# Interleaving the prompt projection with attention, and finer steps of the feed-forward generator, in a two-layer hybrid trunk

**Profile.** How to read it: one execution, slowest core, us unless ns; L and a number is a source line. 1 busy time by engine, 2 the same in 40 slices (tenths; PEclk the granted TensorE clock), 3 DMA queues, 4 the chain that set the end, 5 groups by cost and what they waited for, 6 DMA issues and landing times.

```text
span 10149.0 us, 107267 instructions; the slowest of 8 cores (10096.9 to 10149.0 us)
## 1 busy us (share of the span) xinstructions
PE 5629.2 (55%) x31676; PEld 2691.3 (27%) x31676; DVE 3067.8 (30%) x6990; ACT 3863.5 (38%) x8321; POOL 675.7 (7%) x871
## 2 busy tenths in 40 slices
PE   3455566632157776666534555666321566666665
PEld 1222223322123333333212222232221223333322
DVE  1221111100554445544012221111004544455530
ACT  2344566544132323223123445665441322222231
POOL 0000000012000001001100000000120000010011
PEclk7666776655567778888655667777555788788886
DMA  2110000034235555555721000000342356555567
GB/s 59 34 34 31 29 27 25 24 36 39 50 61 91 93 93 90 88 94 89 111 60 36 34 30 30 26 26 24 36 39 50 57 94 96 91 93 88 92 89 114
DMA packets 825113, 609.01 MB, mean 60 GB/s; under 512 B 194272, under 2 KB 738272, under 8 KB 824544
## 3 DMA queue, kind: packets, MB, share of 16 engines
q0 software_dynamic: 620720, 350.61, 27.7%
q1 hardware_dynamic: 203824, 251.54, 7.6%
HBM read 831.15 MB, written 121.44 MB: 94 GB/s over the span
## 4 chain that ended last, share of the span: by engine, by line
PE 37%; DVE 17%; DMA 17%; ACT 15%; issue 13%; ACTq 1%; DVEq 1%; SPq 0%; POOL 0%; POOLq 0%
PE pb L402 7%; PE pb L1160 6%; DMA wdnb<-w_down 5%; PE pb L610 5%; PE pb L1145 5%; PE pb L563 4%; ACT pts L727 3%; ACT ptw L627 3%; DMA wupb<-w_up 3%; PE pb L1113 2%; PE pb L382 2%; DMA feat_sc<-fe 2%; DMA xt<-x_all 1%; DMA xt<-x 1%; DMA featb<-feat_sc 1%
## 5 line engine op out<-in xcount | busy, mean ns | idle before, releaser
L1145 PE MATMUL pb<-h2T,wupb 128*128 128x512 bf16 (+1 forms) x4608 | 1257.1, 441 | 249.2 <-DMA wupb<-w_up 171.4
L1160 PE MATMUL pb<-wdnb,f2T 128*128 128x512 bf16 x4224 | 1141.2, 430 | 312.3 <-DMA wdnb<-w_down 278.9
L617 ACT ACTIVATE ptw<-pb,biasF 128x512 bf16<-128x512 f32 x1792 | 1076.6, 720 | 3.1 <-PE pb L563 0.4
L610 PE MATMUL pb<-QT,KT 128*128 128x512 bf16 (+3 forms) x2304 | 992.6, 440 | 24.0 <-ACT fac L539 20.2
L402 PE MATMUL pb<-w_in_sb,hT 128*128 128x512 bf16 (+1 forms) x2112 | 707.3, 505 | 132.7 <-ACT hT L393 79.9
L1145 PEld LDWEIGHTS pb<-h2T,wupb 128*128 128x128 bf16 x4608 | 512.0, 118 | 912.4 <-issue 677.1
L1160 PEld LDWEIGHTS pb<-wdnb,f2T 128*128 128x128 bf16 x4224 | 442.5, 108 | 937.9 <-issue 647.7
L1149 ACT ACTIVATE relub<-pb 128x512 f32<-128x512 f32 (+1 forms) x576 | 320.1, 556 | 912.2 <-PE pb L1145 899.4
L563 PE MATMUL pb<-VA,ptw 128*128 128x65 bf16 x7168 | 574.6, 208 | 90.1 <-ACT ptw L617 6.3
L563 PEld LDWEIGHTS pb<-VA,ptw 128*128 128x128 bf16 x7168 | 413.5, 105 | 585.8 <-issue 527.7
L622 DVE TENSOR_TENSOR pb<-pb,maskT 128x128 f32<-128x128 f32 x512 | 152.5, 299 | 1371.3 <-PE pb L610 1312.3
(11 more groups left out here) (215 smaller groups left out, 7492.4 us busy)
## 6 DMA issues: line engine op xcount, KB each, us to landing
wupb<-w_up POOLq DMA_DIRECT2D x288, 512.0 KB, 6.1
wdnb<-w_down POOLq DMA_DIRECT2D x288, 512.0 KB, 6.3
feat_sc<-fe SPq DMA_DIRECT2D x128, 256.0 KB, 2.0
featb<-feat_sc SPq DMA_DIRECT2D x64, 512.0 KB, 5.2
xt<-x_all SPq DMA_DIRECT2D x33, 512.0 KB, 3.7
k_out<-kf SPq DMA_DIRECT2D x66, 256.0 KB, 2.0
v_out<-vf SPq DMA_DIRECT2D x66, 256.0 KB, 2.0
attl<-att_sc SPq DMA_DIRECT2D x66, 256.0 KB, 5.3
```

The costliest lines, as they stand in the source:

```text
L610: kb.op("pe", lambda: nc.tensor.matmul(pbank[sbk][:, 0:wq], lhsT=KT[:, pr, kt * 128:(kt + 1) * 128], rhs=QT[:, pr, h % 2, q0:512], start=T ...
L617: kb.op("act", lambda: nc.scalar.activation(out=pt[:, 0:512], in_=pbank[sbk][:, 0:512], func=AF.Exp, scale=DH ** -0.5, bias=biasF[:, kt, h ...
L1145: kb.op("pe", lambda kt=kt, i=i: nc.tensor.matmul(pbank[bu][:, 0:W], lhsT=wu[:, kt, i * 128:(i + 1) * 128], rhs=h2T[:, kt, 0:W], start=(kt ...
L1160: kb.op("pe", lambda ii=ii, s_=s_, ig=ig: nc.tensor.matmul(pbank[PB_ACC[s_]][:, :], lhsT=f2T[:, ig * 4 + ii, s_ * 128:(s_ + 1) * 128], rhs ...
```

**Old kernel.**

| what | value |
|---|---|
| median time, 2 runs | 10150.74 us (10150.12 to 10151.36) |
| profiled execution, its own time | 10150.14 us |
| span of its slowest core, core 1 | 10149.0 us |
| spans of the 8 cores | 10096.9 to 10149.0 us |
| granted TensorE clock, cores | 0.705 to 0.723 of full speed |
| busy, share of the span | PE 55%, PEld 27%, DVE 30%, ACT 38%, POOL 7% |
| projection of one group of tiles (fifth to eighth) | about 155 us (such as 1465 to 1620 us) |
| granted clock there; in the attention after it | 0.54 to 0.76; 0.73 |
| attention of the eighth group | about 1910 to 2070 us |
| one group of phase B | 270 us (the down projection begins anew near 3545 and 3815 us) |

**Computes.**

```python
h = _rms(x, ln1)
q, k, v, fg, u, hc, gb, gc = split(h @ w_in)
q, k = _rms(q per head, qn), _rms(k per head, kn)
logf = log_sigmoid(fg + bf);  c = cumsum(logf)
att = softmax(q k^T / 8 + c_q - c_k, causal) @ v      # 8 heads of 64, over 4096 keys
ssm = glu(gelu(s5_scan(u)))                            # 16 groups, 64 complex states
conv = gb * short_conv(gc * hc)
x = x + concat(_rms(att), _rms(ssm), _rms(conv)) @ w_out
f = relu(_rms(x, ln2) @ w_up)                          # 1024 -> 4096
x = x + (f * f) @ w_down                               # 4096 -> 1024
```

**Patch.** In phase A the projection becomes a generator that yields after the transposes of h, of q and of k, after v, and after each feature tile; attention yields after each block. `cosched2` issues them in turns: one attention block of group Q, one step of the projection of group Q+1 (of the sample tile, for the last). Q transposed has two buffers. The copies from PSUM of hT, QT, KT, v and the features go from ScalarE to VectorE. In phase B the feed-forward yields after each half of its former steps, 64 in a group in place of 32.

```diff
-        QT = kb.sb("QT", [128, 4, 2, 512], BF16)
-        d_QT = [Dep() for _ in range(4)]
+        QT2 = [kb.sb(f"QT{i}", [128, 4, 2, 512], BF16) for i in range(2)]
+        d_QT2 = [[Dep() for _ in range(4)] for _ in range(2)]
         d_QTz = Dep()
-        kb.op("dve", lambda: nc.vector.memset(QT[:], 0.0), writes=[d_QTz])
+        for QTb in QT2:
+            kb.op("dve", lambda QTb=QTb: nc.vector.memset(QTb[:], 0.0), writes=[d_QTz])
...
-        def token_tile(tg, j, sample=False):
+        def token_tile(tg, j, qpar, sample=False):
+            QT, d_QT = QT2[qpar], d_QT2[qpar]
...
             pb16, b = transpose_to(hb, d_hb, None, None)
-            kb.op("act", lambda: nc.scalar.copy(out=hT[:, :, j * 128:(j + 1) * 128],
-                                                in_=pb16[:, 0:1024].rearrange("p (c t) -> p c t", c=8)),
+            kb.op("dve", lambda: nc.vector.tensor_copy(out=hT[:, :, j * 128:(j + 1) * 128],
+                                                       in_=pb16[:, 0:1024].rearrange("p (c t) -> p c t", c=8)),
                   reads=[pdep[b]], writes=[d_hT[j]])
+            yield
...
             pb16, b = transpose_to(qb, d_qb, None, None, ncols=4)
-            kb.op("act", lambda: nc.scalar.copy(out=QT[0:64, :, 0, j * 128:(j + 1) * 128],
-                                                in_=pb16[0:64, 0:512].rearrange("p (c t) -> p c t", c=4)),
+            kb.op("dve", lambda: nc.vector.tensor_copy(out=QT[0:64, :, 0, j * 128:(j + 1) * 128],
+                                                       in_=pb16[0:64, 0:512].rearrange("p (c t) -> p c t", c=4)),
                   reads=[pdep[b], d_QTz], writes=[d_QT[j]])
-            kb.op("act", lambda: nc.scalar.copy(out=QT[64:128, :, 1, j * 128:(j + 1) * 128],
-                                                in_=pb16[64:128, 0:512].rearrange("p (c t) -> p c t", c=4)),
+            kb.op("dve", lambda: nc.vector.tensor_copy(out=QT[64:128, :, 1, j * 128:(j + 1) * 128],
+                                                       in_=pb16[64:128, 0:512].rearrange("p (c t) -> p c t", c=4)),
                   reads=[pdep[b], d_QTz], writes=[d_QT[j]])
+            yield
             stg(21)
             pk = proj(ATT, ATT)
...
             pv = proj(2 * ATT, ATT)
             stg(221)
             vf, d_vf = vf_r.next()
-            kb.op("act", lambda: nc.scalar.copy(out=vf[:], in_=pbank[pv][:, 0:ATT]), reads=[pdep[pv]], writes=[d_vf])
+            kb.op("dve", lambda: nc.vector.tensor_copy(out=vf[:], in_=pbank[pv][:, 0:ATT]), reads=[pdep[pv]], writes=[d_vf])
...
             stg(23)
+            yield
             pf = proj(C_FG, NH)
...
-                kb.op("act", lambda: nc.scalar.copy(out=fe[:, 0:ntok], in_=pbank[pbi][:, 0:ntok]), reads=[pdep[pbi]], writes=[d_fe])
+                kb.op("dve", lambda: nc.vector.tensor_copy(out=fe[:, 0:ntok], in_=pbank[pbi][:, 0:ntok]), reads=[pdep[pbi]], writes=[d_fe])
                 kb.dma("sp", featT[l][ft * 128:(ft + 1) * 128, tg0 * 128:tg0 * 128 + ntok], fe[:, 0:ntok], reads=[d_fe],
                        writes=[d_feat[l][tg0 + jj] for jj in js])
+                yield
...
         def attention_prompt(Qm):
+            QT, d_QT = QT2[Qm % 2], d_QT2[Qm % 2]
...
                 if len(pend) > LA:
                     emit_pvs(pend.pop(0))
+                yield
...
-        for Qm in range(NQ):
+        def proj_macro(Qm):
             for j in range(4):
-                token_tile(4 * Qm + j, j)
-                stg(3)
-            feature_proj(4 * Qm, 512, [0, 1, 2, 3])
-            stg(4)
-            attention_prompt(Qm)
-            stg(5)
+                yield from token_tile(4 * Qm + j, j, Qm % 2)
+            yield from feature_proj(4 * Qm, 512, [0, 1, 2, 3])
+
+        def proj_sample():
+            yield from token_tile(NTP, 0, NQ % 2, sample=True)
+            yield from feature_proj(NTP, 128, [0])
+
+        def cosched2(ga, gb_):
+            gens = [g for g in (ga, gb_) if g is not None]
+            while gens:
+                for g in list(gens):
+                    try:
+                        next(g)
+                    except StopIteration:
+                        gens.remove(g)
...
-        token_tile(NTP, 0, sample=True)
-        feature_proj(NTP, 128, [0])
+        cosched2(proj_macro(0), None)
+        for Qm in range(NQ):
+            cosched2(attention_prompt(Qm), proj_macro(Qm + 1) if Qm + 1 < NQ else proj_sample())
+        QT, d_QT = QT2[NQ % 2], d_QT2[NQ % 2]
...
                     kb.op("act", lambda fc=fc, i=i: nc.scalar.activation(out=f2T[:, fc * 2 + i, 0:W], in_=rl[:, 0:W], func=AF.Square),
                           reads=[d_rl], writes=[d_f2T[fc // 2]])
-                yield
+                    yield
...
                                 reads=[d_wd, d_f2T[ig]], writes=[pdep[PB_ACC[s_]]])
-                    if ig < 7:
-                        yield
+                        if ii % 2 == 1 and not (ig == 7 and ii == 3):
+                            yield
```

More of the change, by code:

```diff
@@ L448, in token_tile @@
             if not sample:
-                kb.op("act", lambda: nc.scalar.copy(out=KT[:, :, tg * 128:(tg + 1) * 128],
-                                                    in_=pb16[:, 0:512].rearrange("p (c t) -> p c t", c=4)),
+                kb.op("dve", lambda: nc.vector.tensor_copy(out=KT[:, :, tg * 128:(tg + 1) * 128],
+                                                           in_=pb16[:, 0:512].rearrange("p (c t) -> p c t", c=4)),
                       reads=[pdep[b]], writes=[d_KT[tg]])
             else:
-                kb.op("act", lambda: nc.scalar.copy(out=KTs[:, :, :],
-                                                    in_=pb16[:, 0:512].rearrange("p (c t) -> p c t", c=4)),
+                kb.op("dve", lambda: nc.vector.tensor_copy(out=KTs[:, :, :],
+                                                           in_=pb16[:, 0:512].rearrange("p (c t) -> p c t", c=4)),
                       reads=[pdep[b]], writes=[d_KTs])
+            yield
             stg(22)
```

**Outcome.** The kernel now needs 7.3% more time.

The changed kernel takes 10933.87 us (median of 11 runs, 10870.32 to 10982.69) against 10167.56 us of the kernel before on the same chips: ratio 1.0735, 95% interval 1.0699 to 1.0770. It is slower by 7.35%, in the direction forecast, but by more than twice the size, and outside the range of 10080 to 10720 us.

A forecast was written before the change was run, and what follows sets the result against it. Attention was taken as bound by waits behind normalisation, feed-forward as balanced with the S5 chunks, which halved steps break: 294 us against 270 us a group, 14 groups. 10151 - 50 + 340, about 10440 us; range 10080 to 10720 us.

The forecast's parts named there:

- the long rounds: Feed-forward phase: eight of a group's 31 rounds, set by VectorE, stay at 12 us, 98 us together.
- The short rounds: Feed-forward phase: the other 23 rounds of a group fall from about 7.3 us to 4.5 us, 104 us.
- The lone down projection: Feed-forward phase: run alone, 16 loads in two buffers, two loads taking 11.5 us, thus 92 us a group.
- the waits it can enter: Attention phase: blocks enter only the waits for hT and hb; about 8 a group at 0.7 us hidden, 80 us.
- what sharing costs: Attention phase: banks 0, 1 and 7 shared with the scores, and copies moved to VectorE, give back perhaps 30 us.
- The way in which it would have ended not slower: Short rounds fall to 3.5 us, feed-forward phase unchanged; each of 418 interleaved attention blocks hides 0.7 us: 9860 us.

**Why the prediction had the direction right and the size wrong.**

The main cause of the measured time: the halved feed-forward steps break a balance in phase B, the S5, output and feed-forward phase. A group had 32 feed-forward steps beside the 30 rounds of its four S5 chunks. With 64 steps and still one a round, the chunks end within the up projection. Each of their rounds then has half the matmuls to cover the chunk's chain through VectorE and ScalarE, and the down projection runs with nothing beside it. A group took 267 us before and takes 320 us now: the chunks' rounds became shorter by 36 us, but 85 us more of down projection stand alone, and 4 us of up projection. The halved steps alone, put into the kernel before, took it from 10159 to 10845 us (ratio 1.0683); two of them in each round brought it back to 10238 us.

The forecast had this mechanism, and its direction is not luck. Its sizes were wrong in both phases: it expected phase A, projection and attention, to gain 50 us and phase B to lose 340 us, and by the traces they lost 38 and 736 us.

- **The step that failed most: the long rounds.** The forecast took eight rounds of a group as set by VectorE, at 12 us each, 98 us, and let the other 23 fall from about 7.3 us to 4.5 us "at best guess", 104 us. Read from the timelines, ten of the 30 rounds are long. The eight took 106.4 us before and 105.3 us after: that they do not get shorter was right, but they are 13 us long. Two more, the first of a group, which waits for its features, and the fourth, which waits for VectorE's scan, took 21.8 us where the forecast had 4.5 us each. So the long rounds took 127 us in place of 107.
- **The short rounds came out nearly right, and in part by luck.** The 20 that are left took 4.7 us each, and with 4.2 us of up steps behind the last chunk 97.6 us where the forecast had 95. But they fell from 6.2 us and not from 7.3. The feed-forward matmuls run faster in them than in the one round that the forecast read (16 of them in 4.4 us where that row had 5.23), so a halved step took 1.9 us of them out of a round. Only 1.5 us came off its length: a half step no longer covers chains that a full one had just covered. In one group TensorE waits 9.1 us before the transposes of h and 4.5 us before those of attention, where it had waited at neither.
- **What is left of phase B.** The lone down projection took 94.8 us in place of 92, which is right within 3%, and a group took 267 us before in place of 270. Together the forecast was short by 20.1 + 2.6 + 2.8 + 2.8 = 28.3 us a group. Over 14 groups (the seven of each layer that have four chunks beside them) this is the 396 us between the 340 us forecast for phase B and the 736 us measured.
- **Phase A: the waits it can enter were right, what sharing costs was not.** The forecast said that an attention block can't enter TensorE's wait for the normalisation, because the projection yields only behind its transposes, and that it hides 80 us in the waits for hT and hb. By the traces of both layers these two fell by 60.2 us (79.9 to 19.7) and 20.7 us (574.1 to 553.4), 81 us together; in layer 1 the waits before the transposes and the cumulative sum were 616.4 us and are 588.4 us. The Trainium skill (PSUM — Partial Sum Buffer, section Engine vs sequencer instructions) states that matmuls start in program order; the trace agrees, with only 28 of 616 us filled. But the forecast priced the shared banks and the copies on VectorE at 30 us. New waits before the score matmuls (24.0 to 112.3 us), before the feature matmuls (11.4 to 66.8) and of the projection matmuls for ScalarE's exp (none to 78.2) come to 222 us, more than the 81 us and what other waits in the attention became shorter. The new phase A with the old feed-forward steps took 10206 us against 10159 us (ratio 1.0052) in place of 50 us gained. Whether the banks or the moved copies weigh more was not run.
- **The way in which it would have ended not slower did not come about.** It wanted the short rounds at 3.5 us, where they took 4.7, and each interleaved attention block hidden, where phase A lost 38 us.
- **What the loads have in it.** With the halved steps alone the down projection waits more for its weights (278.9 to 419.2 us over the span), the up projection less (171.4 to 141.4). A third buffer for the down weights took 270 us from the kernel before (ratio 0.9744) and 355 us, in a single execution, from the one with halved steps. So the exposed loads are about 90 of the 686 us of the loss.

**What to carry to other kernels.**

When generators are issued in turns, the size of one generator's step sets how much of its work stands beside each step of the other. Count the rounds that each side needs before changing it. Making one side's steps half as long without taking two of them a round packs the other side's chains together, and the rest of the work runs with nothing beside it. And a yield lets work into a wait only if it stands before the waiting instruction in program order; for the projection that would be between the normalisation and its transposes, which no run here tried. Read from each round what it covers, not only from the one with the longest wait: a wait of zero before a transpose may be a chain that is just covered.

**What the runs showed that was not expected.**

A third buffer for the down weights made the kernel before 2.56% faster (ratio 0.9744, 0.9696 to 0.9791), more than the forecast had looked for, which priced these loads only where the down projection runs alone. They land in 6.3 us, and the 16 matmuls of one load are busy 1141.2 / 4224 x 16 = 4.3 us. Its waits for these loads fell from 278.9 to 50.4 us:

```profile
L1160 PE MATMUL pb<-wdnb,f2T 128*128 128x512 bf16 x4224 | 1135.3, 428 | 125.6 <-DVE oeb L1168 74.9 <-DMA wdnb<-w_down 50.4
```

The waits for the loads are 228.5 us less. The wait for VectorE's oeb, which empties the banks in which the down projection adds up, rose from 33.0 to 74.9 us, so that the whole wait before the down matmuls fell by 312.3 - 125.6 = 186.7 us of the 270 us that the kernel gained; where the rest came off was not traced. The Trainium skill (Trainium Kernel Development and Optimization, section Best Practices) advises two buffers to overlap loads with compute; here, where a buffer is reloaded only when all its matmuls are done, the measurement says that a third one pays.
